# Loops over the heads of the expert stage against the same heads written out

## The edit

On TensorE, ScalarE and VectorE the loop of the hardware over the heads becomes a Python loop, so that the same instructions are emitted once for each head. The unit numbers in the waits become constants. TensorE gets five copies in place of one, ScalarE six, VectorE five. The work and its order on each engine are the same.

```diff
                 head(0)
-                with pe.Fori(0, HEADS - 3) as i:
+                for i in range(HEADS - 3):
                     head(i + 1)
                 head(HEADS - 2, next_first=False)
...
                 head(0)
-                with ac.Fori(0, HEADS - 2) as i:
+                for i in range(HEADS - 2):
                     head(i + 1)
                 head(HEADS - 1, True)
...
                     unit(NT + T, T)
-                with ve.Fori(0, HEADS - 3) as i:
+                for i in range(HEADS - 3):
                     for T in range(NT):
                         unit(i * NT + (2 * NT + T), T)
```

## The program it belongs to

```python
q = (nf @ w_q)                       # 8 heads, two halves of 128 each
v1, i1 = top_k(q_half0 @ keys0, 16)
v2, i2 = top_k(q_half1 @ keys1, 16)
cand = (v1[..., :, None] + v2[..., None, :]).reshape(t, 8, 256)
vals, ci = top_k(cand, 16)
idx = e1 * 128 + e2                  # 16 rows per token and head
gates = softmax(vals)
act = gelu(einsum("td,tkd->tk", nf, expert_u[idx])) * gates
out = einsum("tk,tkd->td", act, expert_v[idx])
```

## The kernel as it stood

| | before |
|---|---|
| median of 3 runs | 3088.31 us (3085.14 to 3095.42) |
| the profiled execution, its own time | 3091.28 us |
| its span in the trace | 3089.5 us |
| busy: TensorE, VectorE, GpSimd, ScalarE | 87%, 64%, 54%, 26% |
| gathers' queue, share of 16 DMA engines | 42.3% of the span, 536.90 MB |
| instructions | 33408 |
| instruction queues | 0.79 MB and 0.60 MB |

### Its profile

How to read it: one execution, slowest core, us unless ns; L and a number is a source line. 1 busy time by engine, 2 the same in 40 slices (tenths; PEclk the granted TensorE clock), 3 DMA queues, 4 the chain that set the end, 5 groups by cost and what they waited for, 6 DMA issues and landing times.

```text
span 3089.5 us, 33408 instructions
## 1 busy us (share of the span) xinstructions
PE 2686.7 (87%) x9802; PEld 1237.0 (40%) x9802; DVE 1962.7 (64%) x3902; ACT 799.4 (26%) x1744; POOL 1669.7 (54%) x1018
## 2 busy tenths in 40 slices
PE   7898888888778788877778789999999977999999
PEld 3343333333333333333333673444444434444444
DVE  7847777777767677777657774566335676466523
ACT  2322222222222222222223332222112156222201
POOL 5444444444444444444445766777776620577776
PEclk9999999999999999999988789999999997999999
DMA  4229999999999999999932213333322310233332
GB/s 136 69 100 421 421 417 405 421 406 395 421 381 416 409 413 411 390 409 421 398 128 93 73 35 95 96 102 104 119 92 84 116 41 1 69 101 102 120 101 79
DMA packets 133093, 696.02 MB, mean 225 GB/s; under 512 B 29867, under 2 KB 31180, under 8 KB 67052
## 3 DMA queue, kind: packets, MB, share of 16 engines
q0 software_dynamic: 73728, 536.90, 42.3%
q1 hardware_dynamic: 59244, 157.74, 15.6%
HBM read 686.72 MB, written 7.86 MB: 225 GB/s over the span
## 4 chain that ended last, share of the span: by engine, by line
POOLq 28%; PE 21%; issue 21%; DMA 16%; DVE 10%; DVEq 2%; POOL 1%; ACT 1%; SPq 0%; ACTq 0%
DMA R<-expert_uv_dram,idx 16%; POOLq L2401 13%; POOLq L2399 12%; PE bank L750 10%; PE bank L524 9%; DVE R L1925 5%; POOLq L2443 1%; POOLq L2441 1%; POOL R L2437 1%; ACT Z L1282 1%; PE bank L762 1%; DVE R L1937 1%; POOL R L2426 0%; DVEq L1927 0%; DVE R L1853 0%
## 5 line engine op out<-in xcount | busy, mean ns | idle before, releaser
L750 PE MATMUL bank<-R,Z 128*128 128x512 f32 x2048 | 983.3, 626 | 244.5 <-ACT Z L1282 224.2
L524 PE MATMUL bank<-R 128*128 128x512 f16 (+1 forms) x4608 | 1024.5, 384 | 33.0 <-DVE R L1658 11.3
L2426 POOL DMA_INDIRECT R<-expert_uv_dram,idx x512 | 580.5, 1134 | 771.2 <-PE bank L750 722.0
L2398 POOL TENSOR_TENSOR R<-wring,beat 128x1024 f16<-128x1024 f32 (+2 forms) x226 | 460.1, 2036 | 563.2 <-PE bank L524 517.3
L1925 DVE SCALAR_TENSOR_TENSOR R<-R 128x1024 f32<-128x1024 f32 x512 | 618.1, 1222 | 163.8 <-DMA R<-expert_uv_dram,idx 141.0
L750 PEld LDWEIGHTS bank<-R,Z 128*128 128x128 f32 x2048 | 388.6, 198 | 811.0 <-issue 506.8
L524 PEld LDWEIGHTS bank<-R 128*128 128x128 f16 (+1 forms) x4608 | 449.1, 99 | 605.8 <-issue 45.2
L2400 POOL TENSOR_TENSOR R<-wring,R 128x1024 bf16<-128x1024 f32 (+2 forms) x226 | 524.9, 2323 | 40.4 <-issue 7.5
L1282 ACT ACTIVATE Z<-consts,R 128x128 f32<-128x128 f32 x512 | 177.7, 394 | 460.0 <-DVE R L1937 453.4
L524 PE MATMUL bank<-Z,R 128*128 128x512 f16 (+1 forms) x1056 | 228.3, 379 | 1.5 <-POOLq L2401 1.5
L1275 ACT ACTIVATE R<-R 128x2 f32<-128x2 f32 x256 | 52.1, 204 | 510.0 <-DVEq L1927 509.7
(11 more groups left out here) (310 smaller groups left out, 2422.2 us busy)
## 6 DMA issues: line engine op xcount, KB each, us to landing
wring<-up_dram SPq DMA_DIRECT2D x88, 512.0 KB, 3.5
wring<-down_dram SPq DMA_DIRECT2D x32, 704.0 KB, 4.1
wring<-ple_dram SPq DMA_DIRECT2D x16, 640.0 KB, 3.8
wring<-w_in_dram SPq DMA_DIRECT2D x18, 512.0 KB, 3.6
Z<-w_q_dram SPq DMA_DIRECT2D x16, 512.0 KB
R<-expert_uv_dram,idx POOLq DMA_INDIRECT x512
wring<-glu_dram SPq DMA_DIRECT2D x16, 512.0 KB, 3.6
wring<-ple_a_dram SPq DMA_DIRECT2D x8, 640.0 KB, 5.0
```

Of the source, the lines that this page charges most:

```text
L524: mm = pe.matmul(bank[:, :], low(w) if i else w, low(v) if j else v, start=(start and c == 0 and p == 0), stop=(stop and c == n - 1 and p ...
L750: mm = pe.matmul(banks[2 * par + c][:, :], diag[:, k % 4, :], pairs[:, slot, 1, c * SEQ:(c + 1) * SEQ], start=(k == 0), stop=(k == TOPK - 1))
L2398: po.tensor_tensor(wsp[:, slot, 0, 0:w], src, one.broadcast_to([P, w]), ALU.mult)
L2426: po.indirect_dma_start(pairs[:, slot, :, :].rearrange("p a b -> p (a b)"), None, A["expert_uv"], bass.IndirectOffsetOnAxis(idx[:, n % 2, ...
```

## Expected

The prediction took table-row gathers to bound the expert stage, with backward jumps starving them: a 32 us ceiling over heads 1 to 6, of which 27 us come back, nothing beyond 1560 us, giving 3061 us, range 3051 to 3077.

## Timing with the edit

New time over old: 0.9967, so close to no change.

| | before | after |
|---|---|---|
| median of 20 runs each | 3095.64 us (3077.43 to 3106.19) | 3082.97 us (3065.59 to 3097.52) |
| ratio, 95% interval | | 0.9967 [0.9951, 0.9982] |
| the profiled execution, its span | 3091.28, 3089.5 us | 3067.40, 3065.6 us |
| first to last dot product | 231.06 to 1553.90 us | 230.70 to 1547.86 us |

By the ratio of the runs the kernel is faster by 0.33%, about 10 us (the two medians differ by 12.7 us), where 27 us were forecast; the median came out at 3083 us, above the range. The profiled execution of after is near the fast end of its kernel's runs. Of the 23.9 us between the two spans only about 6 lie in the expert stage; the other 17.9 us lie behind the last dot product, where the two programs are the same. So the two spans alone would size the change wrongly.

A forecast was written before the change was run, and what follows sets the result against it.

The forecast's parts named there:

- 27 us were forecast: Heads 1 to 6 of the expert stage: 27 us come back of a 32 us ceiling; nothing changes beyond 1560 us.
- That gathers bound the stage, and that VectorE's loop ends starve them: Expert stage: gathers set the pace, 421 GB/s in head 0 but 405 in the loop region, about 6.4 us a head lost.
- Straight code also ran as smoothly as forecast: Written-out heads: the added code runs at full rate with gathers saturating DMA, as head 0 does at 421 GB/s.
- the feared slowdown by fetching code: Straight code: fetches queue behind saturated gathers; 20 added stalls of 2 us net would give 3125 us; chance of slower 0.03.
- TensorE's 6.18 us of idle time at a loop end: Loop ends: read as TensorE's own backward jump, paid after VectorE's 5.5 us; GpSimd then sat 9.85 us without a slot.
- the thirteen jumps: Loops over heads: the change removes four backward jumps on VectorE, four on TensorE and five on ScalarE.
- the 32 us between the six heads' 1002 us and 970 us at full rate: Heads 1 to 6: 1002 us now, 970 at 161.7 us a head, so 32 us is the ceiling; 27 come back.
- this stall "stays": Mid-head, where queries are copied out: VectorE's waits for ScalarE and TensorE are not at jumps and stay; no size given.
- The removed register arithmetic in the waits: Waits in the looped heads: the change also removes their register arithmetic; no separate size given.

## Afterwards

### Why the prediction was right in direction and wrong in size

Each head is worked off in four units of about 40 us, a unit being 16 gathers of 1 MB; "bandwidth lost" in a unit is its length less the time that its bytes take at 421 GB/s, the rate of the saturated gathers.

**The main cause of the measured gain** is that the backward jump of VectorE's loop is gone. At each of its four loop ends VectorE stopped for 5.5 to 5.7 us ahead of the next dot product and for another 2.1 us or so ahead of the first weights, each time until about 2 us after a transfer of instructions had started. The unit that ends in the jump took 46.4 us; written out it takes 39.8 to 40.9. With VectorE alone written out the kernel already ran at 0.9961 [0.9938, 0.9985] of before; with TensorE and ScalarE alone it ran at 0.9990 [0.9967, 1.0013].

**That gathers bound the stage, and that VectorE's loop ends starve them: right.** At the fourth loop end GpSimd sat 9.85 us without a free slot before, and no such wait is left there. In the units behind the four loop ends 22 us of bandwidth were lost before (20 in a second profile) and none after. Straight code also ran as smoothly as forecast: the 5.63 us gap came back nowhere, so that the feared slowdown by fetching code didn't come. (The forecast's 3125 us for that case is a slip: 20 stalls of 2 us on 3088.31 us make 3128.)

**That TensorE's 6.18 us of idle time at a loop end was the cost of TensorE's own jump, paid after VectorE's: wrong.** In the rows that gap was put down to "issue", and I took it for a jump. With TensorE written out and VectorE looping it stayed, at 6.62 us; with VectorE written out and TensorE looping it was gone, and the matmuls followed after 0.12 us. It was handed down: VectorE's second stop (2.10 us ahead of the weights), ScalarE's diagonals, TensorE. So of the thirteen jumps only the four of VectorE counted. The trace of before could have said so: between heads 1 and 2 TensorE and ScalarE jump and VectorE doesn't, and TensorE's gap there is 0.12 us.

**That of the 32 us between the six heads' 1002 us and 970 us at full rate 27 would come back: this step failed.** It left 5 us for everything that isn't at a jump, above all the hand-off of the next head's queries in the middle of a head, and took that figure from no row. The full rate itself held: with the lost bandwidth taken off, heads 2 to 6 come to 161.4 to 161.7 us each in all eight profiles. But in straight code these five heads took 165.9 us each in one profile and 165.3 in another (before 167.2 and 167.9), because 21 and 19 us of bandwidth were lost in their second and third units, at the hand-off; before it was 8 and 12 us there. The trace of before could have given the size: head 1, which VectorE already ran as straight code, took 165.0 us (391.8 to 556.8), its third unit at 390 GB/s. Head 0, at 160.7 us, was no measure for the others: its hand-off lost no bandwidth, its third unit running at 422 GB/s.

**What a loop end is worth.** The stop is 5.6 + 2.1 us, but rows asked for ahead of it go on landing meanwhile, so the unit behind a jump ran quicker, 38.9 to 39.8 us against 40.8 to 42.0 without a jump. Jump unit and next unit together fall from 343.2 to 327.7 us over four turns, 15.5 us, or 3.9 a turn; a second pair of profiles has 341.5 and 327.5. The forecast had counted 5.3 us for each of six heads (32 us), less 5 in all, though VectorE has only four loop ends.

**Where the rest of that went.** From first to last dot product the two pairs of profiles differ by 5.7 us and 11.1 us, not by 14 to 15.5. In the first pair the third units, where the next head's queries are handed over, grew from 209.5 to 217.5 us; in the second from 213.2 to 214.1. TensorE idles 3.4 to 3.6 us there in both kernels and then takes 3.67 us for eight matmuls where it is granted its full clock, and up to 6.7 us where it isn't. A third unit lost 0.1 to 3.4 us of bandwidth at a granted clock of 0.96 or more, and 2.6 to 6.3 us at 0.88 to 0.93. The lower clock fell on 4 of 15 hand-offs in the three profiles with VectorE's loop and the old hand-off, and on 8 of 15 in the three without the loop. It varies between two profiles of one program, so the 7.9 us of the first pair are not all to be booked as given back; whether the change makes it more frequent, these few hand-offs don't show. That part of the gain is given back there has another sign: with the hand-off made sooner in both kernels, writing the loops out shortened the stage by 18.1 us, in one profile of each. The prediction had said that this stall "stays", which holds, but it had given it no size from a row.

**Elsewhere.** VectorE lost about 48 us of idle time of its own in heads 2 to 6 and now waits 43.5 us longer for rows. The removed register arithmetic in the waits, up to 0.2 us a time, was off the path: the second units of heads 2 to 6, which have neither jump nor hand-off, sum to 201.9 us in both kernels (202.8 and 201.6 in the second profiles).

**The total.** The 14 to 15.5 us at the turns, less what the rest of each head takes back, make the 6 and 11 us seen in the stage; the ratio of the runs, 0.9967 of 3095.64, is 10 us, with 5.6 to 15.2 us inside its interval. The forecast of 3061 us also stood on three runs of before with a median of 3088.31; twenty have 3095.64, from which even 27 us would lead only to 3068.

The Trainium skill, "Runtime: NRT & Kernel Launch", section "Instruction fetch mechanics", says that code is fetched ahead strictly in sequence, and that a taken branch whose target is outside the buffered window has to wait for a DMA fetch. VectorE's rows agree: 5.63 us at the jump with an instruction transfer starting 2.1 us before its end, and no stop once there is no jump to take. It gives TensorE a buffer of 128 KiB and most engines 32 KiB, which would fit a TensorE that jumps for 0.12 us and whose loop fetched nothing from 560 to 1225 us; that the size of the buffer is the reason isn't shown by a run, as no experiment changed only the length of a loop's body.

What stays open: behind the last dot product the two programs are the same, yet all four profiles with VectorE written out needed 1517.6 to 1526.9 us from there to the end, and all four with its loop 1530.5 to 1543.4. Between 1640 and 1880 us, the granted clock (third column from the right) was, in before and after:

```profile
1640.00:1880.00 240.00, 191.60 (x1037) 136.06 (x1038) 179.25 (x212) 78.57 (x120) 151.78 (x71) 0.81 0.22 69
```

```profile
1640.00:1880.00 240.00, 196.56 (x1111) 133.22 (x1120) 183.66 (x216) 80.48 (x122) 168.71 (x79) 0.87 0.25 78
```

Taken 6 us sooner in after, as its stage ends 6 us sooner (1634 to 1874 us), it is 0.87 again. But the four profiled executions with VectorE written out, 3062.74 to 3067.40 us, are no average ones: of the 52 runs of these four kernels 14 took 3062.74 to 3072.81 us, and the other 38 took 3077.87 us or more. Of the 106 runs with VectorE's loop none took less than 3077.43. So what the median gained may lie in part behind the stage, and neither the medians nor these profiles say how much. Whether an earlier end of the stage lets TensorE run through the next ones at a higher clock, no run here tells.

### What to carry to other kernels

A gap that the profile puts down to "issue" is not proof that the engine made it: follow the operands back to the first engine that stopped, and test it by writing out one engine's loop alone. Write out the loop of the engine whose jump shows a gap ahead of a shared queue; the others can stay loops. Take the reference for "without the stall" from straight code in the same steady state (here head 1, 165.0 us), not from an opening stretch that lost nothing (head 0, 160.7 us), and compare units around the stall and not only the stall. And give every stall that stays a size from a row: here the one left without, the hand-off, cost 19 to 21 us of bandwidth in five heads where 5 us had been left for it.

### What the runs showed of the hardware

- A backward jump over four units cost VectorE 5.5 to 5.7 us and a second stop of 2.1 to 2.6 us some 5 us later, the same from pass to pass under gathers at 421 GB/s. Three instruction transfers of 8 KB went with each jump, about 5 us apart, and the stops ended 2.1 and 1.9 us after the first and the second had started. On TensorE the jumps of the same loop over heads left at most 0.13 us and no instruction transfer, on ScalarE no gap. The Trainium skill, "Advanced Engine Details and Errata", section "Control Flow Timing", has about 51 ns for an unconditional branch; TensorE's gap is within 0.1 us of that, while for VectorE the measurement is a hundred times that and decides.
- The granted clock of TensorE at the same place of the same program differed from run to run: eight 128x512 matmuls took 3.67 us in one profile (granted clock 1.00) and 6.66 us in the next (0.55), behind the same 3.44 us of idle time.
- Runs of one program spread over 32 us (3065.59 to 3097.52), three times the effect; unit times around the turns repeated within 0.4 us in 327 over four profiles, and were the only measure fine enough.
